# Who multiplies the exponentials of a pair of heads by their inverse sums: ScalarE instead of VectorE, in two hybrid layers

## The chip, the core and the metric

The program runs on one core of one Trainium2 chip. Its five engines work side by side and meet by semaphores: TensorE (PE: matrix products and transposes into PSUM), VectorE (DVE), ScalarE (ACT), GpSimd (POOL) and SyncE (SP, which only starts the transfers of the weights). The metric is the time of the kernel on the device in microseconds; lower is better.

## What is computed

Two blocks follow one another. The first is a transformer block with native sparse attention, windowed attention, a gated MLP and a gate at its end. The second puts 16 learned tokens ahead of the 512 (T = 528) and runs two hybrid layers. Each has an attention with 8 heads of 64 dimensions whose keys an indexer selects, a multiscale pool beside it, and gates that merge them:

```python
s = einsum('bqhd,bkd->bqhk', q_idx, k_idx)
score = where(visible, einsum('bqhk,bqh->bqk', relu(s), w_idx * idx_scale), -1e30)
_, sel = top_k(score, 128)
logits = where(valid, einsum('bqhd,bqkd->bqhk', q, k[sel]) * 64**-0.5, -1e30)
p = softmax(logits, axis=-1)
attn = einsum('bqhk,bqkd->bqhd', p, v[sel])
y_a = (attn * silu(gate_a)) @ w_a
y_b = (pool(u_b) * silu(gate_b)) @ w_b
x = x + (sigmoid(merge_a) * y_a + sigmoid(merge_b) * y_b) @ w_out
```

The change is in p: the exponentials of a row are divided by their sum.

## The kernel before

All that is large is float32, split into a high and a low part: GpSimd rounds a weight tile of 128 x 1024 to its high part (line 704) and subtracts it for the low one (line 708), and TensorE makes three products for each product of the reference (line 844). A unit is one such weight tile: 8 chunks x 3 products x one or two spans of tokens. The weights come by SyncE's queue, one unit ahead of the splitting.

The hybrid layer l is planned by `plan2(l)`. Its queries are cut into tiles: tile 0 is the 16 learned tokens, tiles 1 to 4 have 128 queries each. Tile j sees the first 16 + 128 j keys (144, 272, 400, 528). Heads go in pairs (4 pairs for a tile), and a pair of a tile has one slot. The first hybrid layer has tiles 0 to 4, so 20 pairs and slots; the last layer needs no output for the learned tokens, and has 16. `plan["units"]` gives each slot one or two projection units (ga, gb, ub, mg) that are independent of attention and lie between its steps; `plan["side"]` gives it index products, rounds of the selection (MAX8 and MATCH_REPLACE8, lines 2569 and 2570) and the mask `keep` of a later tile; `plan["mixed"]` gives some slots a product of the pool (line 1285). The engines' programs are written out by hand in that order; each engine executes its own in order.

A pair k goes through these steps:
- TensorE: `qk(k)`, scores of both heads into PSUM (line 1350), two slots ahead of its own slot k.
- VectorE: `masked(k)`, adds the mask, takes the row maximum, writes one of three pairs of rows of `probs2` (line 2670), then the negated maxima (line 2674). In slot k-2.
- ScalarE: `exped2(k)`, Exp in place with the row sum (line 1983; an ACTIVATE with bias and scale from columns of SBUF, and a read of the accumulator, for each head). In slot k-2, behind the slot's copies of transposes and its first units.
- VectorE: `weighted(k)`, inverse of the sums (line 2683), the 16 first keys' columns of both heads into `first_probs` (line 2684), and for tiles 1 to 4 the other columns, one multiplication by a column for each head, in place (line 2689). In slot k-1, behind `masked(k+1)` and the gating of pair k-2 (line 2701). Its last instruction raises `weighted2`.
- TensorE: `transpose(turn)`, transposes of at most two key blocks into bank X (lines 1400, 1403 and 863). A pair has one turn for tiles 0 and 1, two for tiles 2 and 3, three for tile 4. Ahead of the first it waits for `weighted2` of the pair. In slot k, behind `qk(k+2)` and the products of the last turn of pair k-1.
- ScalarE: `turned_out2(turn)`, copies the transposes to `pts` (line 2000).
- TensorE: `weigh(turn)`, products with the values (lines 1433, 1428); at the first turn it also waits until VectorE has gated the pair before (line 2701).
- VectorE gates the output (line 2701), ScalarE rounds it (line 2007), VectorE subtracts (line 2709).

Within a slot TensorE does: `qk`, the products of the last turn of the slot before, then transposes, a unit, the next transposes and products, further units; a unit of a slot with index products comes last, with those between its chunks. ScalarE does in the same slot: the rounding of pair s-2, `turned_out2`, the eviction of a unit behind each (lines 1955 to 1961, PSUM to SBUF, through a Tanh for gates), the cast of the pool branch (line 1935), `exped2(s+2)`, further units, and the ReLU of index products (line 1972). What goes ahead of slot 0 stands in `lead`, `lead_act` and `lead_dve`.

Of the kernel before, what the change touches and what calls it, by code (L numbers as in the profile page):

```python
# [16 lines left out]
ALU = mybir.AluOpType  # L17
# [6 lines left out]
META = 16  # L24
# [68 lines left out]
class Tally:  # L93
# [22 lines left out]
    def at(self, name, key):  # L116
        if self.known is None:
            return self.sem(name), 1
        value, loop = self.known.events[name, key]
        if loop is not None:  # L120
            gain = self.known.gains[name, loop]
            if loop == self.loop:
                value = value + self.i * gain
            else:
                value = value + (self.known.trips[loop] - 1) * gain
        return self.sem(name), value
# [14 lines left out]
def build(nc, io, known):  # L141

    ctx = ExitStack()
    with ctx:
# [294 lines left out]
        def rows2(j):  # L439
            return (0, META) if j == 0 else (META + (j - 1) * P, P)  # L440
# [44 lines left out]
        def plan2(l):  # L485
# [7 lines left out]
            if l < LAYERS - 1:  # L493
                lead = lead_act = lead_dve = rest + named("ga0 ga1 ga2") + score_first + named("ga3") + [("weighted", 0)]
                units = ["mg0", "gb0", "ub0 mg1", "mg2", "mg3", "mg4", "mg5", "mg6", "mg7", "mg8", "mg9", "mg12",
                         "gb1", "ub1", "mg13", "gb2", "ub2", "mg14", "gb3 ub3", "mg15", "mg10 mg11"]
                mixed = {3: 0, 14: 1, 17: 2, 19: 3}
                spans = [(2, 0, 3), (3, 3, 8), (4, 8, 14)]
            else:
                two, picks = side_steps(2)[0:HEADS // 2], side_steps(2)[HEADS // 2:]  # L500
                ga, mg = named("ga0 ga1 ga2 ga3"), named("mg0 mg1 mg2 mg3")
                indexed = two[1:3] + mg[0:1] + two[3:] + mg[1:]
                lead = ga[0:2] + two[0:1] + ga[2:3] + score_first + ga[3:] + indexed
                lead_act = ga[0:2] + two[0:1] + ga[2:] + score_first + indexed
                lead_dve = rest + ga[0:2] + score_first + two[0:1] + ga[2:3] + [("weighted", 0)] + ga[3:] + two[1:] + picks
                units = ["gb0", "ub0", "mg4", "mg5", "mg6", "mg7", "mg8", "mg9", "mg12", "gb1", "ub1", "mg13",
                         "gb2 ub2", "mg14", "gb3 ub3", "mg15", "mg10 mg11"]
                mixed = {2: 0, 11: 1, 13: 2, 15: 3}
                spans = [(3, 0, 5), (4, 5, 10)]
# [81 lines left out]
        def probs_of(k, r):  # L591
            return probs2[:, 2 * (k % 3) + r, :]
# [245 lines left out]
        def _(pe):  # L838
# [387 lines left out]
            for l in range(LAYERS):  # L1226
# [162 lines left out]
                def transpose(turn):  # L1389

                    k, b = turns[turn]
                    j = pairs[k][0]
                    m = rows2(j)[1]
                    if b == 0:
                        pe.wait_ge(*at("weighted2", (l, k, 1)))
                    pe.wait_ge(*(at("turned_out2", (l, turn - 1)) if turn else at("rq", l)))
                    for e in range(b, min(b + 2, j + 1)):
                        k0, kn = rows2(e)
                        if e == 0 and j == 0:
                            mm = pe.matmul(X[0:2 * META, 0, 0:m], first_probs(k)[0:m], ident[0:m, 0:m], start=True, stop=True)  # L1400
                            continue
                        if e == 0:
                            pe.transpose(X[:, 0, 0:m], first_operand(k), ident)
                            continue
                        for r in range(2):
                            c0 = turned_col(b, e, m) + r * m
                            mm = turned(X[0:kn, 0, c0:c0 + m], probs_of(k, r)[0:m, k0:k0 + kn], kn, ident[0:m, 0:m])
                    mm.then_inc(*tick("turned2", (l, turn)))
# [112 lines left out]
        def _(act):  # L1521
# [323 lines left out]
            for l in range(LAYERS):  # L1845
# [129 lines left out]
                def exped2(k):  # L1975
                    j, pair = pairs[k]
                    m, n = rows2(j)[1], seen2(j)
                    act.wait_ge(*at("neg_max2", (l, k)))
                    for r in range(2):
                        pr = probs_of(k, r)[0:m, 0:n]  # L1980
                        st = stats2(k, m)[:, :, r:r + 1]
                        h = 2 * pair + r
                        act.activation(pr, pr, ACT.Exp, bias=st[:, 1, :], scale=rq[0:m, 0, j, h:h + 1],
                                       accum_out=st[:, 2, :]).then_inc(*tick("exped2", (l, k, r)))

                def turned_out2(turn):
                    k, b = plan["turns"][turn]
                    j = pairs[k][0]
                    m = rows2(j)[1]
                    act.wait_ge(*at("turned2", (l, turn)))  # L1990
                    if turn >= 2:
                        act.wait_ge(*at("weighed2", (l, turn - 2)))
                    c0_, c1 = 0, turned_col(b, min(b + 2, j + 1) - 1, m) + 2 * m
                    if b == 0:

                        c1 = 3 * m
                    if j == 0:
                        ins = act.copy(pts[0:2 * META, turn % 2, 0:m], X[0:2 * META, 0, 0:m])
                    else:
                        ins = act.copy(pts[:, turn % 2, c0_:c1], X[:, 0, c0_:c1])  # L2000
                    ins.then_inc(*tick("turned_out2", (l, turn)))
# [15 lines left out]
                for kind, what in plan["lead_act"]:  # L2017
                    if kind == "index":
                        index(*what)
                    elif kind == "qk":  # L2020
                        exped2(what)
                    elif kind in ("ga", "mg"):
                        fill((kind, what))
                        if (kind, what) == ("ga", 0):
                            act.wait_ge(*at("q_squares", (l, 7)))
                            for j in plan["tiles"]:
                                m = rows2(j)[1]
                                ins = act.activation(rq[0:m, 2, j, :], X[0:m, 0, j * 8:j * 8 + 8], ACT.Sqrt,
                                                     bias=eps_tok[0:m, j:j + 1], scale=1.0 / HD)
                            ins.then_inc(*tick("rq_rms", l))  # L2030
# [6 lines left out]
                for s in range(plan["slots"]):  # L2037
                    if s >= 2:
                        a_high(s - 2)
                    spacers = list(plan["units"][s])  # L2040
                    indices = [what for kind, what in plan["side"][s] if kind == "index"]
                    woven = spacers.pop() if indices else None
                    turn0 = last_turn[s - 1] + 1 if s else 0
                    for turn in range(turn0, last_turn[s] + 1):
                        turned_out2(turn)
                        if spacers:
                            fill(spacers.pop(0))
                        if turn == turn0 and s - 1 in plan["mixed"]:
                            fill(("pm", plan["mixed"][s - 1]))
                    if s + 2 < plan["slots"]:  # L2050
                        exped2(s + 2)
                    for f in spacers:
                        fill(f)
                    for what in indices:
                        index(*what)
                    if woven:
                        fill(woven)
# [25 lines left out]
        def _(dve):  # L2083
# [382 lines left out]
            for l in range(LAYERS):  # L2466
# [211 lines left out]
                def weighted(k):  # L2678
                    j, pair = pairs[k]
                    m, n = rows2(j)[1], seen2(j)  # L2680
                    st = stats2(k, m)
                    dve.wait_ge(*at("exped2", (l, k, 1)))
                    chain(dve.reciprocal(st[:, 3, 0:2], st[:, 2, 0:2]))
                    ins = dve.tensor_tensor(first_probs(k)[0:m].rearrange("p (r c) -> p r c", r=2),
                                            probs2[0:m, 2 * (k % 3):2 * (k % 3) + 2, 0:META],
                                            st[:, 3, 0:2].unsqueeze(2).to_broadcast([m, 2, META]), ALU.mult)
                    for r in range(2 if j else 0):
                        pr = probs_of(k, r)[0:m, META:n]
                        ins = dve.tensor_scalar(pr, pr, st[:, 3, r:r + 1], None, ALU.mult)
                    ins.then_inc(*tick("weighted2", (l, k, 1)))  # L2690

                def gate_out(k):

# [212 lines left out]
```

## Time and profile before

| | us |
|---|---|
| median of 3 runs | 1535.16 (1532.74 to 1535.86) |
| the profiled execution | 1529.96, its span 1528.2 |
| TensorE matmuls busy | 1474.9 (97%) |
| GpSimd busy | 974.2 (64%) |
| VectorE busy | 935.7 (61%) |
| ScalarE busy | 548.9 (36%) |
| slots of the first hybrid layer | about 815 to 1037 |
| lead and slots of the last layer | about 1210 to 1435 |

The times count from the start of the span. An engine can be busy and still not set the time: what counts is the idle time of the engine on which the end depends, and what ended it. Matmuls are pipelined, so that each row's duration overlaps that of the next; two starts give the rate. The granted clock is TensorE's, as a share of 2.4 GHz.

### The profile page before, as it was taken

The numbers are of one execution on the slowest core, as the hardware profiler recorded it, in microseconds if no ns is written. First come the engines' busy times: TensorE is split into PE (matmuls) and PEld (weight loads), VectorE is DVE, ScalarE is ACT, GpSimd is POOL, SyncE is SP. The second block draws the span as 40 slices with busy tenths as digits, with TensorE's granted clock in tenths as the row PEclk, the third lists the DMA queues.
The fourth block names the chain that finished last, engine by engine and source line by source line (L and its number), as shares of the span: only waits on it lengthen the run. The fifth ranks groups of instructions, "written<-read, shape, count | busy, mean of one in ns | idle before, by whom it ended". The sixth has DMA issues, their size and how long they took to land.

```text
span 1528.2 us, 24064 instructions
## 1 busy us (share of the span) xinstructions
PE 1474.9 (97%) x8440; PEld 1193.9 (78%) x8440; DVE 935.7 (61%) x1970; ACT 548.9 (36%) x1253; POOL 974.2 (64%) x1496
## 2 busy tenths in 40 slices
PE   8998998999999999999989999999998999999999
PEld 7776556678777778877989888899996877678777
DVE  7875764676676640037785989644458689774341
ACT  5346664433333310035465343331135523333100
POOL 7533434555665688875886545558889765356795
PEclk9999999999999999999999999999999999999999
DMA  7211000222222332332232211123222221121323
GB/s 260 74 43 42 15 29 28 69 83 96 92 87 95 96 98 95 97 97 74 86 100 82 70 56 60 52 70 119 83 98 84 97 84 56 42 70 56 98 96 110
DMA packets 39694, 123.75 MB, mean 81 GB/s; under 512 B 5680, under 2 KB 8624, under 8 KB 38832
## 3 DMA queue, kind: packets, MB, share of 16 engines
q1 hardware_dynamic: 36912, 114.84, 22.9%
q10 hardware_dynamic: 2688, 7.66, 1.6%
q8 instruction: 60, 0.98, 0.3%
q14 instruction: 34, 0.28, 0.1%
HBM read 118.18 MB, written 4.26 MB: 80 GB/s over the span
## 4 chain that ended last, share of the span: by engine, by line
PE 78%; DVE 13%; POOL 3%; issue 3%; ACT 2%; DMA 1%; SPq 0%; POOLq 0%; DVEq 0%; ACTq 0%
PE ps L844 62%; PE ps L1350 3%; PE ps L863 2%; PE ps L857 2%; DVE score L2570 2%; DVE score L2569 2%; PE ps L968 2%; POOL wlo L708 2%; PE ps L1433 2%; PE ps L1053 2%; POOL whi L704 1%; PE ps L1428 1%; DVE probs L2591 1%; DVE hl L2502 1%; POOL wlo L821 1%
## 5 line engine op out<-in xcount | busy, mean ns | idle before, releaser
L844 PE MATMUL ps<-hh,whi 128*128 128x512 f32 (+1 forms) x1448 | 514.6, 355 | 5.2 <-DVE hl L2358 1.7
L844 PE MATMUL ps<-hl,whi 128*128 128x512 f32 (+1 forms) x1448 | 501.6, 346 | 0.0
L844 PE MATMUL ps<-hh,wlo 128*128 128x512 f32 (+1 forms) x1448 | 500.5, 346 | 0.0
L704 POOL TENSOR_SCALAR whi<-raw 128x256 fp32r<-128x256 f32 x564 | 262.9, 492 | 324.6 <-PE ps L844 321.8
L708 POOL TENSOR_TENSOR wlo<-raw,whi 128x256 fp32r<-128x256 f32 x564 | 440.2, 811 | 11.8
L844 PEld LDWEIGHTS ps<-hh,whi 128*128 128x128 f32 x1448 | 272.6, 188 | 65.5 <-issue 18.0
L844 PEld LDWEIGHTS ps<-hh,wlo 128*128 128x128 f32 x1448 | 272.8, 188 | 34.9
L844 PEld LDWEIGHTS ps<-hl,whi 128*128 128x128 f32 x1448 | 272.7, 188 | 31.8 <-issue 1.0
L801 POOL TENSOR_TENSOR wlo<-raw,whi 128x256 fp32r<-128x256 f32 x160 | 134.8, 873 | 92.7 <-ACT whi L1737 92.7
L844 PE MATMUL ps<-plain_high,whi 128*128 128x264 f32 (+2 forms) x232 | 74.0, 319 | 6.6 <-POOL wlo L708 6.3
L844 PE MATMUL ps<-plain_high,wlo 128*128 128x264 f32 (+2 forms) x232 | 72.0, 311 | 0.0
L844 PE MATMUL ps<-plain_low,whi 128*128 128x264 f32 (+2 forms) x232 | 72.0, 310 | 0.0
L844 PE MATMUL ps<-acth,whi 128*128 128x512 f32 x176 | 69.6, 396 | 2.0 <-POOL wlo L708 2.0
L1957 ACT ACTIVATE merge<-ps 128x264 f32<-128x264 f32 (+1 forms) x48 | 22.1, 460 | 131.9 <-PE ps L844 131.9
L844 PE MATMUL ps<-actl,whi 128*128 128x512 f32 x176 | 69.4, 394 | 0.0
L844 PE MATMUL ps<-acth,wlo 128*128 128x512 f32 x176 | 69.4, 394 | 0.0
L2124 DVE TENSOR_TENSOR tmp<-tmp 128x512 f32<-128x512 f32 x12 | 10.2, 853 | 90.1 <-ACT tmp L1775 90.0
L1737 ACT ACTIVATE whi<-raw 128x1024 fp32r<-128x1024 f32 x40 | 42.1, 1053 | 52.7 <-PE ps L844 52.7
L2569 DVE MAX8 score<-score 128x8 f32<-128x272 f32 (+3 forms) x100 | 56.6, 566 | 2.8
L2384 DVE TENSOR_TENSOR tmp<-ps,rstd 128x512 f32<-128x512 f32 x22 | 15.2, 692 | 67.0 <-PE ps L844 67.0
L2570 DVE MATCH_REPLACE8 score<-score 128x272 f32<-128x272 f32 (+3 forms) x100 | 54.8, 548 | 0.0
L1674 ACT COPY pts<-ps 128x512 f32<-128x512 f32 (+1 forms) x62 | 33.1, 544 | 54.9 <-PE ps L863 54.4
(383 smaller groups left out, 2702.9 us busy)
## 6 DMA issues: line engine op xcount, KB each, us to landing
raw<-in_w SPq DMA_DIRECT2D x196, 512.0 KB, 3.5
kept<-x ACTq DMA_DIRECT2D x2, 1056.0 KB, 6.0
x<-kept ACTq DMA_DIRECT2D x2, 1056.0 KB, 7.1
raw<-in_w SPq DMA_DIRECT2D x16, 128.0 KB, 2.7
out<-x SPq DMA_DIRECT2D x8, 256.0 KB, 4.5
raw<-in_w SPq DMA_DIRECT2D x6, 256.0 KB, 3.2
raw<-in_w SPq DMA_DIRECT2D x4, 384.0 KB, 3.2
x<-in_x SPq DMA_DIRECT2D x2, 512.0 KB, 8.0
```

The costliest lines, as they stand in the source:

```text
L704: ins = pool.tensor_scalar(whi[s][:, c:c + PIECE], raw[s][:, c:c + PIECE], 1.0, 0.0, ALU.mult, ALU.add)
L708: ins = pool.tensor_tensor(wlo[s][:, c:c + PIECE], raw[s][:, c:c + PIECE], whi[s][:, c:c + PIECE].bitcast(F32), ALU.subtract)
L801: ins = pool.tensor_tensor(wlo[s][:, c:c + PIECE], raw[s][:, c:c + PIECE], whi[s][:, c:c + PIECE].bitcast(F32), ALU.subtract)
L844: mm = pe.matmul(out, lhs, rhs, start=start and n == 0, stop=stop and n == 2)
L857: mm = pe.matmul(out, extra_part(n, w, k), a, start=k == 0 and t == 0, stop=k == DC - 1 and t == 2)
L863: return pe.transpose(out, rows, id_)
L968: pe.matmul(score_bank(r)[:, 0:nk], q1[half * HD:(half + 1) * HD, c, t * P:(t + 1) * P], keys, start=True, stop=True).then_inc(*tick("scor ...
L1350: mm = pe.matmul(ps[0:m, mine[0] % 2 if n <= 512 else a // TH, 0:w], lhs, rhs[:, a:a + w], start=True, stop=True)
L1674: act.copy(pts[0:P if kind == "cmp" else kn, turn % 2, 0:wide_], bank[0:P if kind == "cmp" else kn, 0:wide_]).then_inc(*tick("turned_out", ...
L1737: act.activation(whi[s][:], raw[s][:], ACT.Copy).then_inc(ty.sem("weight_high"), 1)
L2569: chain(dve.max(top8, sc))
L2570: chain(dve.match_replace(out=sc, in_to_replace=top8, in_values=sc, imm_value=-3e38))
```

## The change

In both hybrid layers the multiplications of the columns beyond the first 16 go to ScalarE, as ACTIVATE Copy with the inverse sums as a scale column. VectorE makes only the inverse and the first keys' columns and raises `weighted2`. ScalarE has a new step `weighted2(k)`, in slot k-1 behind `exped2(k+1)` and ahead of the slot's further units and ReLUs. It waits for VectorE's `weighted2`; its second instruction raises `exped2`, and TensorE's transposes of tiles 1 to 4 wait for that. Tile 0 has no such columns and is as it was. In the last layer's lead the step of pair 0 comes behind both `exped2` of the lead. In the first hybrid layer `lead_act` is the list of all engines and held that entry already; pair 0 is tile 0 there, and the step returns at once.

```diff
-                lead_act = ga[0:2] + two[0:1] + ga[2:] + score_first + indexed
+                lead_act = ga[0:2] + two[0:1] + ga[2:] + score_first + [("weighted", 0)] + indexed
...
                     if b == 0:
-                        pe.wait_ge(*at("weighted2", (l, k, 1)))
+                        pe.wait_ge(*(at("exped2", (l, k, "weighted")) if j else at("weighted2", (l, k))))
...
+                def weighted2(k):
+
+                    j, pair = pairs[k]
+                    m, n = rows2(j)[1], seen2(j)
+                    if j == 0:
+                        return
+                    act.wait_ge(*at("weighted2", (l, k)))
+                    for r in range(2):
+                        pr = probs_of(k, r)[0:m, META:n]
+                        ins = act.activation(pr, pr, ACT.Copy, scale=stats2(k, m)[:, 3, r:r + 1])
+                    ins.then_inc(*tick("exped2", (l, k, "weighted")))
...
+                    elif kind == "weighted":
+                        weighted2(what)
...
                     if s + 2 < plan["slots"]:
                         exped2(s + 2)
+                    if s + 1 < plan["slots"]:
+                        weighted2(s + 1)
                     for f in spacers:
...
-                    for r in range(2 if j else 0):
-                        pr = probs_of(k, r)[0:m, META:n]
-                        ins = dve.tensor_scalar(pr, pr, st[:, 3, r:r + 1], None, ALU.mult)
-                    ins.then_inc(*tick("weighted2", (l, k, 1)))
+                    ins.then_inc(*tick("weighted2", (l, k)))
```

## Rows read from the trace of the kernel before

**Rows 1.** The page, part 1: busy us, share of the span, instructions.
```profile
PE 1474.9 (97%) x8440; PEld 1193.9 (78%) x8440; DVE 935.7 (61%) x1970; ACT 548.9 (36%) x1253; POOL 974.2 (64%) x1496
```
**Rows 2.** Windows: stretch, length, busy us by engine, granted clock, DMA share, GB/s.
```profile
815.00:1037.00 222.00, 220.37 (x1744) 194.61 (x1743) 157.10 (x437) 79.54 (x230) 123.75 (x208) 1.00 0.20 63
1137.00:1235.00 98.00, 93.09 (x464) 74.81 (x464) 69.76 (x100) 55.12 (x112) 79.72 (x116) 1.00 0.28 92
1235.00:1440.00 205.00, 198.39 (x1091) 149.14 (x1090) 142.61 (x373) 63.43 (x157) 114.23 (x192) 0.98 0.20 66
```
**Rows 3.** Timeline of TensorE: start, us, operation, [idle before, releaser].
```profile
903.40 0.44 PE L1433 MATMUL ps<-pts,v 128*64 128x128 f32 x4 [0.89 <-DVE score L2701]
...
1173.11 0.50 PE L844 MATMUL ps<-plain_high,whi 128*128 128x512 f32 x1 [1.99 <-POOL wlo L708]
...
1287.80 0.73 PE L1350 MATMUL ps<-kT,q 64*128 64x272 f32 x4 [0.72 <-DVE x L2647]
...
1301.74 0.55 PE L1433 MATMUL ps<-pts,v 128*64 128x128 f32 x4 [2.83 <-DVE score L2701]
```
**Rows 4.** Windows of 2 us behind 1302 (1304 to 1308 reads 0.50 too).
```profile
1302.00:1304.00 2.00, 2.00 (x11) 1.37 (x9) 0.71 (x3) 0.82 (x4) 0.00 (x0) 0.50 0.27 109
...
1308.00:1310.00 2.00, 2.00 (x11) 1.45 (x12) 0.00 (x0) 0.51 (x2) 0.00 (x0) 0.81 0.00 0
```
**Rows 5.** Lines by form, VectorE, 815 to 1440: busy us, mean ns.
```profile
L2689 DVE TENSOR_SCALAR probs<-probs,small 128x512 f32<-128x512 f32 x16 | 7.0, 477 | 0.0
L2689 DVE TENSOR_SCALAR probs<-probs,small 128x256 f32<-128x256 f32 x16 | 6.7, 462 | 0.0
...
L2689 DVE TENSOR_SCALAR probs<-probs,small 128x384 f32<-128x384 f32 x16 | 6.5, 447 | 0.0
...
L2689 DVE TENSOR_SCALAR probs<-probs,small 128x128 f32<-128x128 f32 x16 | 5.8, 407 | 0.0
```
**Rows 6.** Timeline of VectorE near 1301.
```profile
1295.88 0.96 DVE L2689 TENSOR_SCALAR probs<-probs,small 128x256 f32<-128x256 f32 x2
...
1301.40 0.29 DVE L2701 SCALAR_TENSOR_TENSOR score<-ps,sila 128x128 f32<-128x128 f32 x1
```
**Rows 7.** Lines by form, ScalarE, 700 to 1528: busy us, mean ns.
```profile
L1983 ACT ACTIVATE probs<-probs,small,score 128x528 f32<-128x528 f32 x16 | 13.1, 826 | 0.0
...
L1823 ACT ACTIVATE plain_high<-x,lvec 128x528 fp32r<-128x528 f32 x16 | 11.8, 737 | 37.5 <-DVE x L2776 35.9 <-DVE x L2456 1.6
...
L1868 ACT ACTIVATE hh<-probs 128x528 fp32r<-128x528 f32 x16 | 10.3, 646 | 9.5 <-DVE probs L2496 9.1
...
L1983 ACT ACTIVATE probs<-probs,small,score 128x144 f32<-128x144 f32 x16 | 8.0, 501 | 4.5 <-DVE small L2674 4.5
...
L1960 ACT ACT_TABLE_LOAD x4 | 5.1, 1283 | 0.1
```
**Rows 8.** Timeline of ScalarE: the first, one whole and the last pair.
```profile
878.86 0.19 ACT L1983 ACTIVATION_READ_ACCUMULATOR probs<-probs,small,score 128x1 f32 x1
...
1332.07 0.60 ACT L1957 ACTIVATE merge<-ps 128x512 f32<-128x512 f32 x1 [5.10 <-PE ps L844]
1332.57 0.37 ACT L2000 COPY pts<-ps 128x256 f32<-128x256 f32 x1
...
1334.15 0.19 ACT L1983 ACTIVATION_READ_ACCUMULATOR probs<-probs,small,score 128x1 f32 x1
1334.24 0.29 ACT L2007 CAST ah<-score 128x128 fp32r<-128x128 f32 x1
...
1411.40 0.31 ACT L2007 CAST ah<-score 128x128 fp32r<-128x128 f32 x1
```
**Rows 9.** Timeline of TensorE: the first transposes of the same three pairs.
```profile
878.18 0.27 PE L1403 MATMUL ps<-const,score 128*128 128x128 f32 x1
...
1334.21 0.33 PE L1403 MATMUL ps<-const,score 128*128 128x128 f32 x1
...
1411.94 0.33 PE L1403 MATMUL ps<-const,score 128*128 128x128 f32 x1
```

## The prediction

> **What bounds the kernel now.** I read the page first, then the busy times by stretch, the waits of TensorE, the rows of VectorE and ScalarE by shape, and last the timeline slot by slot. The page has TensorE busy for 97% of the span and ScalarE for 36% [rows 1]. The change touches two stretches: the attention slots of the first hybrid layer (815 to 1037 us) and of the last one (1235 to 1440 us). TensorE is busy for 220.4 of 222 us in the first and 198.4 of 205 in the second; VectorE has 157 and 143 us there, ScalarE only 80 and 63 [rows 2]. So TensorE sets the time, and another engine counts only where TensorE waits for it. The waits that VectorE causes in the slots, and that a lighter VectorE can take away, are few: 0.89 us at 903.40, 0.72 at 1287.80, 2.83 at 1301.74 [rows 3]. (One more, at 1256, has a long selection by VectorE before it, which began at 1235 when TensorE's scores allowed it; no removed work lies between. It stays.) The 2.83 us have a second price. Behind them the granted clock reads 0.50 in three slices of 2 us and 0.81 in the next [rows 4], where 0.50 is 1.2 GHz and 1.00 is 2.4: 3 x 1.0 + 0.38 = 3.4 us of work lost.
>
> **What is removed.** VectorE loses 64 multiplications: 16 of each width, 5.8 + 6.7 + 6.5 + 7.0 = 26.0 us busy [rows 5]. From 1264.5 to 1301.4 VectorE is busy without a gap, and in that time it multiplies four pairs (0.47, 0.48, 0.61 and 0.96 us, the last one shown [rows 6]), 2.5 us in all. By 1287 it is 1.56 us ahead, more than the 0.72 us for which TensorE waited there; by 1301 it is 2.5 us ahead, and TensorE will come later itself (below). I take all three waits as gone: 0.89 + 0.72 + 2.83 = 4.4 us, and with the long one the fall of the clock, 3.4 us. Together 7.8 us back. What is late next in those slots is ScalarE, which is the change's other side.
>
> **What is added: the price of a pair.** ScalarE gets 64 ACTIVATEs, Copy with a scale that is a column of SBUF, 128 partitions x 128 to 512. The nearest row is the same form at 528 elements, 737 ns (line 1823). The slope comes from two widths of the Exp, (826 - 501) / (528 - 144) = 0.846 ns an element [rows 7]. So one takes 0.40, 0.51, 0.615 and 0.72 us at widths 128, 256, 384, 512. Two that follow one another overlap by 0.10: a 0.60 us eviction starts at 1332.07, the next instruction at 1332.57 [rows 8]. A pair then takes twice one less 0.10: 0.70, 0.91, 1.13, 1.35 us. From below: if the column costs nothing, the row without one (line 1868, 646 ns at 528) makes each pair 0.18 us cheaper [rows 7]. From above: the Exp of the same width has two columns of SBUF and takes 0.09 us more, 0.18 for a pair [rows 7]. I take the middle, the row of the very form.
>
> Outside, one page differs a little. The Trainium skill, "ScalarE: Activation LUTs", section "What ACT_TABLE_LOAD costs", has 186 ns + 0.833 ns an element, 93 ns more for a pointer operand, and 93 ns of overlap. By that a pair would be an estimated 0.68 to 1.32 us, and the sum below 0.6 us less. This trace has no Copy of these widths from SBUF, so the case decides nothing yet.
>
> **Where it lies.** Busy time on ScalarE would be free; its place is not. In slot s ScalarE copies out the transposes, evicts the projection unit, runs the two Exps of pair s+2, and only then, new, multiplies pair s+1. TensorE ends that unit at the same moment at which ScalarE starts to evict it, then has only the scores of pair s+3 (line 1350) and the last products of pair s (lines 1433 and 1428) before it must transpose pair s+1. Before, that pair had long been scaled by VectorE. The wait on TensorE stands ahead of the transposes, and the next unit of 24 or 48 matmuls is queued behind it. Nothing covers the wait.
>
> One slot in full, the last layer's pair 8 of width 384. The second Exp's accumulator read starts at 1334.15, and the instruction behind it at 1334.24, 0.10 later [rows 8]. There the pair of multiplications goes in. It ends at 1334.25 + 1.13, and TensorE starts 0.05 us after a release (VectorE ended at 1301.40 + 0.29, TensorE started at 1301.74 [rows 3, 6]): 1335.43. TensorE began these transposes at 1334.21 [rows 9]. Wait: 1.22 us. ScalarE's chain in the slot hangs on the eviction that waited 5.10 us for TensorE, so a later TensorE moves both, and the waits of the slots add.
>
> The same subtraction for all 32 pairs with such multiplications, each from its own two rows (first and last shown [rows 8, 9]; in the last pair of a layer no Exp comes ahead, and the multiplications follow the last copy of the transposes):
> First hybrid layer, pairs 5 to 19: 1.53 (878.86 + 0.10 + 0.70 + 0.05 - 878.18), 0.78, 0.99, 1.21, 0, 0.57, 0.79, 1.00, 1.05, 0.72, 0, 1.79, 1.36, 1.38, 0.86. Sum 14.0. Pair 4 has over 7 us of room.
> Last layer, pairs 2 to 15: 0.78, 0.40, 1.97, 0.88, 0, 0.99, 1.22, 0.99, 1.30, 0.94, 0, 1.41, 1.41, 0.86 (1411.40 + 1.35 + 0.05 - 1411.94). Sum 13.2. Pairs 0 and 1 have over 6 us of room. The 1.97 is 2.22 by the raw rows, less 0.97 because ScalarE's cast of the pool branch (1288.65) need not wait for VectorE and can follow the eviction at 1287.68, plus 0.72 because TensorE doesn't wait there either.
> In all 27.2 us in 25 waits, 1.1 us each. The zeros are pairs whose transposes come behind index scores, or behind a pool mix and the scores of a wide pair.
>
> Edits at nothing: the early multiplication of pair 0 on ScalarE (0.7 us at 1230, ahead of ReLUs that VectorE takes 2 us later); ScalarE's wait for the inverse (VectorE makes it behind one gate product and two small operations after the row maxima, 0.8 us, while the two Exps of the other pair take 1.0 to 1.7 us with their reads; if VectorE were later, the difference would add); the DMA queues, which no moved step touches; the weight splitting of GpSimd, for which TensorE doesn't wait in these slots. After a stop the first matmuls may start slower; I leave that at 0, at most 0.1 us each.
>
> **Sum.** +27.2 - 4.4 - 3.4 = +19.4 us. The profiled execution took 1529.96 us (1528.2 span and 1.8 around it) and would take 1549.4. The median of the runs is 1535.16, 5.2 above the profiled one; on it the sum gives 1554.6, and I forecast 1555. Its own range: pairs 0.18 us cheaper in 25 waits give +14.9, that is 1550; pairs 0.18 dearer (4.5) and slower restarts (2.5) give +26.4, 1561.5.
>
> **Rivals.**
> A. The clock gives way. TensorE would stop for 1.1 us in almost every slot, and a fall costs 3.4 us [rows 4]. Falls in eight of the 25 slots would be 27 us more: 1582. Against it: between 1137 and 1235 TensorE idled 4.9 of 98 us, once for 1.99, with the clock at 1.00 [rows 2, 3]; no new stop is longer than that. The Trainium skill, "TensorE: Matmul & The Clock Gate", section "A second HAM failure mode: psum-queue depth-cycling", speaks for it: frequent small idles between groups of matmuls can make the clock swing between its levels. By that rule the time would be near this rival's.
> B. Faster: VectorE sets the pace of the slots, not TensorE. Then ScalarE's extra work lies under waits that are there anyway, and 7.8 us come back: 1527. For it: VectorE is busy for 70% of both stretches [rows 2], and the late waits at 1287 and 1301 are its own [rows 3]. It decides if the 25 waits come to less than 7.8 us, 0.31 each in place of 1.09, that is if ScalarE's pair were ready 0.8 us earlier than its rows allow. Against it: the three waits above are all that TensorE spends on VectorE in slots with removed work ahead of them.
> C. Half hidden: ScalarE pulls the pair ahead in many slots, or multiplies faster than any of its rows. 13.6 us of waits, less 7.8: 1541.
> D. The added Copy brings table loads, two a slot at 1.28 us each [rows 7], some 75 us: 1610. Against it: Exp, Tanh, ReLU and copies already follow one another in these slots without a load.
>
> **How the numbers follow.** Forecast 0.78, A 0.07, B 0.06, C 0.07, D 0.02. What this kernel's measurement can tell from no change is about 0.2%, 3 us. B holds the faster cases (0.05) and some of no change; no change at all 0.03 with the edge of C; slower 0.92. The range 1546 to 1565 takes the forecast's own, 4 us below for part of C, and 3.5 above for one fall of the clock.
>
> **What would show it.** In the changed profile: TensorE's transposes (lines 1403 and 863) idle before them in some 25 places, released by ScalarE's new line, 0.4 to 2 us each, 27 us in sum; pairs of ACTIVATEs of 0.40 to 0.72 us; VectorE 26 us less busy; no waits at the places of [rows 3] in the slots, and no slices at 0.50 near 1302. It is wrong if the transposes don't wait, if ScalarE's new pair stands ahead of the Exps, or if the granted clock falls in many slots.

## The result, and the profile after

The changed kernel takes 1552.78 us (median of 4 runs, 1551.54 to 1557.17) against 1534.66 for the kernel before (4 runs): ratio 1.0118 [1.0097, 1.0138], 18.1 us slower. I had forecast 1555, 20 us slower than the median of then. In a second comparison (below, with 15 runs of the kernel before) the same kernel was 22.4 us slower. The profiled execution took 1557.17 us, its span 1555.4.

The page after, busy times and the chain's shares by engine:

```profile
PE 1485.3 (95%) x8440; PEld 1200.1 (77%) x8440; DVE 916.2 (59%) x1906; ACT 577.9 (37%) x1317; POOL 972.0 (62%) x1496
...
PE 80%; ACT 5%; DVE 5%; POOL 5%; issue 3%; DMA 1%; SPq 0%; POOLq 0%; DVEq 0%; ACTq 0%
```

Against [rows 1], ScalarE has 29.0 us more work, VectorE 19.5 less. No engine is near TensorE, yet the time rose. So place is the suspect, not load; run 1 below tests it. The windows after (stretch, length, busy us by engine, clock, DMA share, GB/s), first the two stretches that answer to [rows 2], then small ones that are used further down:

```profile
815.00:1050.00 235.00, 221.94 (x1722) 194.44 (x1722) 152.70 (x416) 97.82 (x271) 123.29 (x208) 0.99 0.19 59
1250.00:1460.00 210.00, 196.47 (x1091) 147.12 (x1089) 138.02 (x349) 80.73 (x200) 113.74 (x189) 1.00 0.19 58
910.00:912.00 2.00, 0.65 (x4) 0.41 (x5) 1.72 (x5) 1.39 (x4) 1.92 (x4) 0.97 0.00 0
912.00:914.00 2.00, 2.00 (x10) 1.11 (x10) 0.00 (x0) 1.38 (x4) 1.02 (x2) 0.50 0.01 4
914.00:916.00 2.00, 2.00 (x9) 1.14 (x9) 0.00 (x0) 0.99 (x4) 0.00 (x0) 0.50 0.80 260
916.00:918.00 2.00, 2.00 (x10) 2.00 (x10) 1.21 (x2) 1.11 (x2) 0.00 (x0) 0.50 0.01 2
...
1310.00:1312.00 2.00, 0.58 (x6) 0.30 (x2) 1.90 (x6) 2.00 (x7) 1.92 (x5) 1.00 0.00 0
```

In the first stretch TensorE was idle for 1.6 of 222 us before; now it is idle for 13.1 of 235. What ended the idle time is in the waits of TensorE (released engine, tile and line; releaser: us in total, times, longest), the first hybrid layer ahead of the gap and the last one behind it:

```profile
PE ps L1403 <- ACT probs L1995: 12.5, 13, 1.7
PE ps L863 <- ACT pts L2012: 0.6, 1, 0.6
...
PE ps L1403 <- ACT probs L1995: 12.0, 12, 1.8
PE ps L844 <- ACT merge L1957: 0.8, 1, 0.8
PE ps L1350 <- DVE small L2686: 0.8, 1, 0.8
```

L1995 is ScalarE's new multiplication: 25 waits, 24.5 us, and their sizes repeat within 0.01 us in the profile of run 5. The other waits are those of before, except one: the wait at 1256 was 1.43 us and is 0.79 now (1277). VectorE's three waits of [rows 3] are gone. The new multiplications by shape (busy us, mean ns of one):

```profile
L1995 ACT ACTIVATE probs<-probs,small 128x512 f32<-128x512 f32 x16 | 10.6, 716 | 0.0
...
L1995 ACT ACTIVATE probs<-probs,small 128x384 f32<-128x384 f32 x16 | 8.9, 606 | 0.0
...
L1995 ACT ACTIVATE probs<-probs,small 128x256 f32<-128x256 f32 x16 | 7.2, 498 | 0.0
...
L1995 ACT ACTIVATE probs<-probs,small 128x128 f32<-128x128 f32 x16 | 5.4, 388 | 0.0
```

And the slot that the prediction worked out in full, the last layer's pair 8, now on ScalarE (timeline: start, us, operation, [idle before, releaser]):

```profile
1351.29 0.60 ACT L1957 ACTIVATE merge<-ps 128x512 f32<-128x512 f32 x1 [5.11 <-PE ps L844]
...
1353.36 0.19 ACT L1983 ACTIVATION_READ_ACCUMULATOR probs<-probs,small,score 128x1 f32 x1
1353.45 1.11 ACT L1995 ACTIVATE probs<-probs,small 128x384 f32<-128x384 f32 x2
1354.46 0.29 ACT L2019 CAST ah<-score 128x128 fp32r<-128x128 f32 x1
```

TensorE's timeline after: the first and the longest of its new waits, two that follow one another in narrow slots, the one at 910 with its neighbour, that of pair 8, and the last:

```profile
884.84 0.33 PE L1403 MATMUL ps<-const,score 128*128 128x128 f32 x1 [1.34 <-ACT probs L1995]
893.28 0.33 PE L1403 MATMUL ps<-const,score 128*128 128x128 f32 x1 [0.59 <-ACT probs L1995]
901.93 0.33 PE L1403 MATMUL ps<-const,score 128*128 128x128 f32 x1 [0.81 <-ACT probs L1995]
...
910.78 0.33 PE L1403 MATMUL ps<-const,score 128*128 128x128 f32 x1 [1.02 <-ACT probs L1995]
...
911.90 0.69 PE L863 MATMUL ps<-const,probs 128*128 128x128 f32 x2 [0.57 <-ACT pts L2012]
...
1312.39 0.33 PE L1403 MATMUL ps<-const,score 128*128 128x128 f32 x1 [1.82 <-ACT probs L1995]
...
1354.62 0.33 PE L1403 MATMUL ps<-const,score 128*128 128x128 f32 x1 [1.12 <-ACT probs L1995]
...
1439.16 0.33 PE L1403 MATMUL ps<-const,score 128*128 128x128 f32 x1 [0.79 <-ACT probs L1995]
```

The slot of pair 8 reads as the prediction has it: an eviction that waited 5.11 us for TensorE, the Exps, the multiplications at once behind the second accumulator read, and TensorE's transposes 0.06 us after their end (1353.45 + 1.11). I had 1.22 us for this wait; it is 1.12. The last row to read is VectorE's, at the place of the old wait of 2.83:

```profile
1320.36 0.44 DVE L2686 CUSTOM_DVE_ANT_0 probs<-ps,keep 128x272 f32<-128x272 f32 x1 [1.33 <-PE ps L1350]
```

VectorE now waits for TensorE where TensorE waited for VectorE.

### The profile page after: what moved, and what is told of

The parts are those of the page before. It is cut to its first block, busy times and chain, and to the rows that moved or that the text cites. A ratio compares the mean times of both kernels' runs of the same rounds, so it can differ in the third digit from the quotient of the medians.

```text
span 1555.4 us, 24064 instructions
## 1 busy us (share of the span) xinstructions
PE 1485.3 (95%) x8440; PEld 1200.1 (77%) x8440; DVE 916.2 (59%) x1906; ACT 577.9 (37%) x1317; POOL 972.0 (62%) x1496
## 4 chain that ended last, share of the span: by engine, by line
PE 80%; ACT 5%; DVE 5%; POOL 5%; issue 3%; DMA 1%; SPq 0%; POOLq 0%; DVEq 0%; ACTq 0%
PE ps L844 66%; POOL wlo L708 2%; PE ps L863 2%; PE ps L1350 2%; PE ps L857 2%; ACT probs L1983 2%; POOL whi L704 2%; PE ps L968 2%; PE ps L1053 2%; ACT probs L1995 1%; PE ps L1433 1%; PE ps L1403 1%; POOL wlo L821 1%; DVE score L2586 1%; PE ps L989 1%
## 5 line engine op out<-in xcount | busy, mean ns | idle before, releaser
L1957 ACT ACTIVATE merge<-ps 128x264 f32<-128x264 f32 (+1 forms) x48 | 22.1, 460 | 133.7 <-PE ps L844 133.7
```

## The experiments

Theory 1 is the prediction's: the place of ScalarE's pair behind two Exps costs the time. Its terms were 27.2 us of waits, less 4.4 and 3.4 us for VectorE's waits and a fall of the clock. The rivals are on the sizes: that the relief of VectorE is smaller, that the clock is not the change's doing, that load and not place counts. Each time is compared with the kernel before on the same chip. A difference in us is taken from the ratio (ratio less 1, times the median of before); the plain difference of medians is up to 1.1 us away from it, and is named where that matters.

**1. Place: the multiplications ahead of the slot's Exps.**

```diff
+                    if s + 1 < plan["slots"]:
+                        weighted2(s + 1)
                     if s + 2 < plan["slots"]:
                         exped2(s + 2)
-                    if s + 1 < plan["slots"]:
-                        weighted2(s + 1)
```

> The changed kernel with one edit: in each slot ScalarE multiplies pair s+1 ahead of the two Exps of pair s+2, not behind them. Theory 1 (place): the 24.5 us of waits come from standing behind the Exps. The pair is then ready 1.0 to 1.7 us sooner; of 25 waits about 4 stay (0.3 to 0.8 us, the last pair of each layer among them), 2.6 us in sum, and the 4.4 us of waits on VectorE and the fall of the clock near 1302 (3.4 us) stay away in large part. Time 4 to 5 us below the kernel before, some 1530. Rival (load): ScalarE's 29 us more work delays evictions or the copies of transposes wherever it stands; then at least 10 us over before, 1545 or more. Rival (no relief): place explains the waits but the lighter VectorE gives nothing; 1536 to 1538.

Measured: 1535.42 us, ratio 1.0015 [1.0001, 1.0029] to before (1532.67, 23 runs). Its waits of TensorE over both layers:

```profile
PE ps L1403 <- ACT probs L1995: 2.6, 4, 0.8
PE ps L863 <- ACT pts L2012: 2.3, 2, 1.2
```

The same load on ScalarE, two calls exchanged, and 24.5 us of waits become 2.6. So place is what costs. It is no gain, though, where I had expected 4 to 5 us. The Exps are now later by a pair, and what stands behind them on ScalarE is later too, above all the copies of the second transposes of a slot: the two waits for copies below were 0.57 us each before, and the third, on the gating, is what is left of the 2.83.

```profile
906.09 0.44 PE L863 MATMUL ps<-const,probs 128*128 128x128 f32 x2 [1.21 <-ACT pts L2012]
...
1303.31 0.44 PE L863 MATMUL ps<-const,probs 128*128 128x128 f32 x2 [1.05 <-ACT pts L2012]
1304.81 0.44 PE L1433 MATMUL ps<-pts,v 128*64 128x128 f32 x4 [1.06 <-DVE score L2714]
```

All of TensorE's waits in the slots of both layers come to 7.1 us here and to 7.0 us before (26.4 in the changed kernel). The 2.3 us by which this kernel is slower are not in its profile, and stay open.

**2. The relief alone: the kernel before, without VectorE's 64 multiplications.**

```diff
-                    for r in range(2 if j else 0):
-                        pr = probs_of(k, r)[0:m, META:n]
-                        ins = dve.tensor_scalar(pr, pr, st[:, 3, r:r + 1], None, ALU.mult)
```

> The kernel before without the 64 multiplications of the columns beyond the first 16: no engine multiplies them, so that part of the computation is left out. It gives the value of a lighter VectorE alone. Theory 1: the waits of 0.89, 0.72 and 2.83 us go (at most 1 us stays, since TensorE comes sooner too) and with them the fall of the clock near 1302: 6 to 8 us below before, 1527 to 1529. Rival (relief is worth nothing, the waits went only because TensorE itself came later): within 1 us of before.

Measured: 1529.72 us, ratio 0.998 [0.9968, 0.9992]: 3.0 us faster, between my 6 to 8 and the rival's 1. The waits of 0.89 and 0.72 are gone, the one of 2.83 is not:

```profile
1302.47 0.69 PE L1433 MATMUL ps<-pts,v 128*64 128x128 f32 x4 [1.97 <-DVE score L2698]
```

VectorE comes as early as its 2.5 us of missing work let me expect: counted from the layer's first transposes (1252.00 before, 1255.18 here), it starts this gating 2.45 us sooner (1301.40 before, 1302.13 here). But TensorE, freed of waits ahead of it, is at the same point 1.59 us sooner. So the wait is only 0.86 us shorter. The clock fell behind it as before (0.50 from 1304 to 1308).

**3. The cover: VectorE multiplies as before, ahead of its signal, and ScalarE multiplies by a column of ones.**

```diff
+                    for r in range(2 if j else 0):
+                        pr = probs_of(k, r)[0:m, META:n]
+                        dve.tensor_scalar(pr, pr, st[:, 3, r:r + 1], None, ALU.mult)
...
-                        ins = act.activation(pr, pr, ACT.Copy, scale=stats2(k, m)[:, 3, r:r + 1])
+                        ins = act.activation(pr, pr, ACT.Copy, scale=ones[0:m, 0:1])
```

> The changed kernel, but VectorE makes its 64 multiplications as before (ahead of its signal) and ScalarE makes its own by a column of ones. ScalarE's cost without VectorE's relief. By the prediction's books the 7.8 us come from the lighter VectorE, so they would be missing: 1560. Rival (cover): the waits that ScalarE adds ahead of those places make TensorE 3 to 4 us later, so that VectorE, as late as before, is in time anyway: within 1.5 us of the changed kernel, 1552 to 1554.

Measured: 1556.03 us, ratio 1.0158 [1.0139, 1.0176], +24.2. Its waits in the last layer:

```profile
PE ps L1403 <- ACT probs L1995: 12.0, 12, 1.8
PE ps L1350 <- DVE small L2686: 1.4, 1, 1.4
PE ps L844 <- ACT merge L1957: 0.8, 1, 0.8
```

The time lies between the two expectations and decides nothing; the trace does. There is no wait at the places of 0.89, 0.72 and 2.83, though VectorE has all its work. They are covered because TensorE stops for ScalarE earlier in each slot. What a lighter VectorE is worth in the changed kernel is the difference from run 5: 1.8 us by the ratios (24.2 - 22.4), 0.9 by the medians, which the intervals don't resolve; 0.6 of it is in the trace, the wait at 1256 (1.4 here, 0.8 with the lighter VectorE).

**4. The last layer alone** (the first keeps VectorE's multiplications).

```diff
-                        pe.wait_ge(*(at("exped2", (l, k, "weighted")) if j else at("weighted2", (l, k))))
+                        pe.wait_ge(*(at("exped2", (l, k, "weighted")) if j and l == 1 else at("weighted2", (l, k))))
...
-                    if j == 0:
+                    if j == 0 or l != 1:
...
+                    for r in range(2 if j and l != 1 else 0):
+                        pr = probs_of(k, r)[0:m, META:n]
+                        ins = dve.tensor_scalar(pr, pr, st[:, 3, r:r + 1], None, ALU.mult)
```

> The change in the last layer alone; the first hybrid layer is as before. By the two traces the last layer's part is 12.0 us of waits less 3.6 and 0.6 on VectorE and 3.4 of the clock, +4.3 us: 1539. Rival (parts don't add, for instance since the clock falls at another place): 1534 or 1545.

Measured: 1539.57 us, ratio 1.0047 [1.003, 1.0064], +7.2 (freed of the clock as in run 5, +9.5), with the 12 waits of 12.0 us in the last layer and none on ScalarE's pair in the first. That is 2.9 us above the +4.3 expected; the 1539 us were met from a base 2 us lower. Of the 2.9, 1.7 us are a fall of the clock at 1292 in this profile, where I had counted on none.

**5. The changed kernel again**, unedited, beside more runs of the kernel before.

> The changed kernel again, unedited, beside the runs of the others. The traces, with the slices of low clock taken off, give +22.2 us between the first transposes of the first hybrid layer and the last ones of the last; the first four runs gave +18.1. Theory 1 (the clock's falls are spread at random over every run of either kernel, some 7 to 10 us in a run): +20 to +23. Theory 2 (the kernel before loses more by the clock, since it always falls near 1302, and the change ends that): +17 to +19.

Measured: 1555.18 us (4 runs) against 1532.27 (15 runs), ratio 1.0146 [1.0131, 1.0162], +22.4. The forecast gain from the clock is not there. The mean granted clock of the kernel before was 0.9937 over 23 runs and 0.9945 over 15; the changed kernel's was 0.9952 and 0.9948 over 4 each. With 1 less the mean clock as the lost share, that is 9.7 and 8.5 us lost in the mean run of before, 7.4 and 8.2 after. Freed of this, the means of the runs are 1523.7 before and 1546.3 after: +22.6.

This subtraction is coarse, since a fall costs nothing where TensorE would have waited anyway. One at 1195 in the changed kernel's profile shows it. Before, TensorE waited for VectorE behind the same stretch; after, the slow clock fills that wait:

```profile
1180.42 0.52 PE L1350 MATMUL ps<-kiT,qi 64*128 64x144 f32 x4 [1.45 <-DVE qi L2597]
```

The same matmul after, and the one that starts the stretch:

```profile
1194.34 0.50 PE L844 MATMUL ps<-plain_high,whi 128*128 128x512 f32 x1 [1.99 <-POOL wlo L708]
1201.68 0.52 PE L1350 MATMUL ps<-kiT,qi 64*128 64x144 f32 x4
```

The two kernels are 21.23 us apart ahead of the fall (1173.11 [rows 3], 1194.34) and 21.26 behind it; one at 778 is the same. A count without this flaw follows one matmul through both profiles, as all have the same 8440 in the same order. The changed kernel is 5.2 us late at pair 4's first transposes (870.71, 875.87), mostly by falls near 100 and 123, and 27.2 us late at its last matmul. That leaves 22.0 us from there on, with nothing subtracted. Run 5 has 3.8 and 25.8, again 22.0.

**6. The first layer alone.** The edit is that of run 4 with layer 0 in the place of 1.

> The change in the first hybrid layer alone. By the traces +12.7 us: 13 waits of 12.5 us in sum ahead of the transposes there, less the 0.89 us on VectorE, and nothing in the last layer. With the last layer's part (+7 to +9 us) it should give the whole change. Rival (the layers lean on each other): under 10 or over 15.

Measured: 1549.26 us, ratio 1.0112 [1.0096, 1.0127], +17.1, its clock at a mean of 0.9915; freed of the clock as above, +12.1. Its waits of TensorE, both layers:

```profile
PE ps L1403 <- ACT probs L1995: 12.5, 13, 1.7
...
PE ps L1433 <- DVE score L2717: 2.9, 1, 2.9
PE ps L1350 <- DVE small L2686: 1.4, 1, 1.4
...
PE ps L1350 <- DVE x L2663: 0.7, 1, 0.7
```

With the last layer as before, its three waits on VectorE are back in full (2.9, 1.4, 0.7), some 20 us later. A lighter VectorE in the first layer does nothing for them. By time the rival's range is hit (over 15), not my +12.7, but not because the layers lean on each other: I had left out the fall of the clock at 912, which costs 3.4 us in this profile too, and 12.7 + 3.4 = 16.1. Runs 4 and 6 together give +24.3 against run 5's +22.4, which the intervals don't tell apart.

**7. An earlier place, for few pairs:** ScalarE multiplies only pairs 0 to 5 of the last layer, and does so ahead of the cast of the pool branch and of the Exps, or behind the ReLUs in slots with index products. VectorE makes all others (the conditions are those of run 4, with `by_act` in the place of the layer).

```diff
+        def by_act(l, k):
+            return l == LAYERS - 1 and k <= 5
...
+                        if turn == last_turn[s] and s + 1 < plan["slots"] and not indices:
+                            weighted2(s + 1)
                         if turn == turn0 and s - 1 in plan["mixed"]:
...
-                    if s + 1 < plan["slots"]:
-                        weighted2(s + 1)
                     for f in spacers:
                         fill(f)
                     for what in indices:
                         index(*what)
+                    if s + 1 < plan["slots"] and indices:
+                        weighted2(s + 1)
```

> ScalarE multiplies only the last layer's pairs 0 to 5, the ones behind whose selection VectorE is late, ahead of the slot's pool cast and Exps (in the slot with index products behind its ReLUs); VectorE multiplies all others. No wait on ScalarE's pair before a transpose; the last layer gains what it gains without any scaling up to there, some 3 us; 2 to 3.5 us below before. Rival: VectorE's late work is on the path anyway and ScalarE's copies of transposes come late behind the pair, as in e1: no difference.

Measured: 1529.1 us (11 runs) against 1532.27, ratio 0.9986 [0.9977, 0.9995]: 2.1 us faster than the kernel before (3.2 by the medians), and the fastest of those that leave nothing out. TensorE waits nowhere for ScalarE's pair. The rest is where run 2 left it, a chain in which one engine's relief is passed to the next:

```profile
1298.91 0.44 PE L867 MATMUL ps<-const,probs 128*128 128x128 f32 x2 [1.05 <-ACT pts L2016]
1300.42 0.70 PE L1437 MATMUL ps<-pts,v 128*64 128x128 f32 x4 [1.07 <-DVE score L2723]
```

The 2.83 us became 1.07 on VectorE, and 0.57 on ScalarE's copy became 1.05. All waits in the slots are 3.7 us, against 7.0 before; but 0.7 of the difference stands in the first layer, which is as before here: its wait of 0.89 on VectorE reads 0.22 in this run and in run 4, so that wait varies by itself.

**8. The cost doubled: ScalarE multiplies each pair twice**, the second time by ones.

```diff
-                        ins = act.activation(pr, pr, ACT.Copy, scale=stats2(k, m)[:, 3, r:r + 1])
+                        act.activation(pr, pr, ACT.Copy, scale=stats2(k, m)[:, 3, r:r + 1])\
+                            .then_inc(*tick("exped2", (l, k, "scaled", r)))
+                    act.wait_ge(*at("exped2", (l, k, "scaled", 1)))
+                    for r in range(2):
+                        pr = probs_of(k, r)[0:m, META:n]
+                        ins = act.activation(pr, pr, ACT.Copy, scale=ones[0:m, 0:1])
```

> The changed kernel, but ScalarE multiplies each pair twice, the second time by a column of ones and only when the first is done. If nothing covers its place, every one of the 25 waits grows by a whole pair, 0.73, 0.95, 1.16 or 1.37 us by width, and two of the four pairs without a wait get one: 28 us more, about 1579. If the waits have cover beside the Exps, less than half of that.

Measured, one execution: 1604.93 us, 49.8 above run 5. The waits, first layer and last:

```profile
PE ps L1403 <- ACT probs L2000: 26.4, 13, 3.1
...
PE ps L1403 <- ACT probs L2000: 25.6, 13, 2.8
```

52.0 us in 26 waits, 27.5 more than with one pair: this part is as expected, but for one new wait in place of two. The other half is the clock. The windows of the two layers' slots:

```profile
820.00:1090.00 270.00, 241.97 (x1811) 214.18 (x1810) 149.93 (x408) 110.54 (x293) 132.21 (x222) 0.95 0.18 59
1290.00:1510.00 220.00, 191.52 (x1013) 142.28 (x1012) 123.01 (x306) 91.11 (x213) 101.40 (x169) 0.93 0.16 51
```

0.05 x 270 + 0.07 x 220 = 28.9 us lost here, where the kernel with one pair has 0.99 and 1.00. Slice by slice over the whole profile it is 34.1 us against run 5's 10.3, so 27.5 + 23.8 = 51.3 for the 49.8 measured. So rival A's mechanism exists, at stops of 2.0 us a slot in the mean. With stops of 1.0 us there is one fall in these slots, the one at 912.

## Why the prediction was right, and where it was lucky

- **TensorE waits for ScalarE in some 25 places:** shown. 25 waits, and the four later pairs that I had at zero have none. The sum is 24.5 us, not 27.2: 12.5 in the first layer where I had 14.0, and 12.0 in the last where I had 13.2. Each wait was forecast 0.1 too long in the mean: 0.15 to 0.19 in the first waits of each layer (1.53, measured 1.34), 0.07 to 0.11 in the later ones; one, the last layer's pair 5, was forecast 0.09 too short. Pair 8 shows why: the multiplications start 0.09 after the read, end at 1354.56, and TensorE starts 0.06 later, all as forecast, but TensorE comes to the wait at 1353.50, 0.14 after the read's start, where it was 0.06 before [rows 8, 9]. So 0.08 of the 0.10 us is TensorE's own later arrival, which is told below.
- **The price of a pair:** 0.70, 0.91, 1.13 and 1.35 us were forecast; a pair of 384 lasts 1.11, and twice the single durations less 0.10 gives 0.68, 0.90, 1.11 and 1.33. The slope taken from two Exps was a good guide. What the prediction quoted of the Trainium skill ("ScalarE: Activation LUTs", section "What ACT_TABLE_LOAD costs") gives 0.68 to 1.32, and the trace agrees with it slightly better than with my interpolation, which is within 0.02 us too. Its rule makes a single instruction 386 ns at width 128 and 706 at 512; measured are 388 and 716.
- **The waits add up through the slots:** shown. From the first transposes of pair 4 to those of pair 19, the first hybrid layer takes 144.3 us before and 160.3 after; less the 3.4 us of slow clock at 910, that is +12.7. In the last layer, pair 0 to pair 15, it is 159.9 less 3.4 against 165.9: +9.4. Together 22.1, where the count by one matmul gives 22.0. Runs 6 and 4 have the two layers apart, freed of the clock: +12.1 and +9.5.
- **A stop costs more than its wait:** I set slower restarts at 0, at most 0.1 us each. In the narrow slots the first transposes of pairs 6 and 7 lie 8.65 us apart (893.28, 901.93), of which 0.81 is the wait, against 7.62 before: 0.22 more. The balance over both layers is 24.5 - 4.4 - 0.6 = 19.5 of waits against the 22.1, so 2.6 us, 0.1 each. To leave the term out did no harm, though, and to add its 2.5 us to my 27.2 would have been wrong: a TensorE that restarts slower reaches the next wait later and waits less there, as in pair 8. Waits and restarts together are 24.5 + 2.6 = 27.1 us.
- **4.4 us back from a lighter VectorE:** the waits are gone, the reason was wrong. They go with VectorE's full work too (run 3), since TensorE comes later by itself; alone, without the stops, the relief is 3.0 us (run 2). Because stops and relief hit the same slots, the sum is right by cover. And the 0.89 us among them is 0.2 in runs 4 and 7, whose first layer is unchanged: it was read from one execution.
- **3.4 us back from the clock:** failed as a step. The fall near 1302 goes with the old wait: it stands in four of the five profiles whose last layer keeps that wait in whole or in part (before, runs 2, 6 and 7; not run 1, with 1.06 us left). It is in neither profile of the changed kernel, where the clock stays at 1.00 in 1310 to 1312 though TensorE is busy for only 0.58 of 2 us. (Runs 3 and 4 still have half of it, at 1309 and 1292.) What I left out is that the stops can bring a fall of their own. There is one of the same size at 912 to 918, behind the waits of 1.02 and 0.57 us, in this profile and in those of runs 5 and 6 (run 3 has half of it, at 908 to 914), and in none of the kernel before or of runs 1, 2, 4 and 7. The recorded clocks point the same way. The last layer's change alone loses 3.0 us less to the clock in the mean run than before (run 4: 6.7 against 9.7), the first layer's alone 4.7 us more (run 6: 13.2 against 8.5). These means scatter: run 1 loses 9.7 us, as before, though its one profile has neither fall. So the new fall takes what the old one gives, and the term should have been 0. Why the clock falls at 912 and not behind the longer wait of 1.82 us is not shown.
- **Luck in the sum:** with 27.1 for 27.2, what was wrong in +19.4 is the clock's 3.4 us and the 0.6 us of the next point: 19.4 + 3.4 - 0.6 = 22.2, where the count by one matmul has 22.0. That the first comparison gave 18.1, and so came nearer to my 19.4, is scatter that no run explains.
- **The wait at 1256 stays:** it fell by 0.64 us, and only with the lighter VectorE (run 3 has 1.4). So removed work does lie ahead of it, against what I wrote. In the last layer VectorE has a single such multiplication ahead of that wait, pair 0's in the lead:

```profile
1229.70 1.50 DVE L2689 TENSOR_SCALAR probs<-probs,small 128x128 f32<-128x128 f32 x2
```

Run 7, where ScalarE makes it, has 0.8 us; run 6, where VectorE does, has 1.4.

- **VectorE 26 us less busy:** it is 19.5. The 26.0 summed the rows of line 2689, which overlap the next rows, and two other groups of the same steps took longer after: 11.0 us against 8.9 (line 2700, 2684 before) and 11.2 against 8.8 (2690, 2674 before). Why those are longer is not shown.
- **B, VectorE sets the pace:** false in the changed kernel. Its wait of 1.33 us at 1320 says the opposite. **D, table loads:** false; the profile has the table loads of before (4 at line 1960), and ScalarE's 29.0 us are the multiplications (32.1 busy by line, overlaps counted twice). **C:** false in this order of calls; run 1, with the pair ahead of the Exps, hides nine tenths of the waits. **A:** one fall of 3.4 us in place of eight, at this size of stop. The rule of the Trainium skill that was named for it ("TensorE: Matmul & The Clock Gate", section "A second HAM failure mode: psum-queue depth-cycling") is borne out in that strength only by run 8, with its longer stops.

What stays open: the +18.1 of the first comparison against +22.4 of the second. Their kernels before differ by 2.4 us in the median, those after by 2.4 the other way; the clock explains part of single runs (1551.54 has 0.999, 1557.17 has 0.992), not the whole.

## What to carry to other kernels

Before work is moved to an idle engine, look at its place in that engine's order: here 36% busy ScalarE cost 22 us because the moved pair stood behind two Exps and ahead of what TensorE needs next. The wait to be expected is the ready time by the engine's own rows, less the time at which the consumer starts today, and these waits add when the producer's chain starts from the consumer. Relief of another engine in the same slots must not be added beside it: count it once the new stops are in. If the change is to remove a fall of the clock, ask also which new stop may bring one, and don't price either from one profile.

## What the runs showed of the hardware

- The granted clock was below 1.00 in every execution of this kernel: a mean of 0.9937 over 23 runs, 9.7 us of 1533. Some falls keep their place from profile to profile (1300 to 1308 in those of before, run 2 and run 7, and at 1320 in run 6, behind waits of 1 to 3 us), others stand in stretches that no edit touches (26, 98, 122, 776, 1192). One costs 1.7 or 3.4 us, or nothing where TensorE would have waited anyway (778 and 1195 after).
- Stops of 1.0 us a slot, mostly 8 to 11 us apart, went with one fall of 3.4 us in the slots, while the mean clock stayed at 0.995; stops of 2.0 us brought it to 0.979 and cost nearly as much again as the added stops themselves (run 8, one execution).
- A Copy from SBUF with a scale column takes ScalarE 388, 498, 606 and 716 ns at 128, 256, 384 and 512 elements. The means of [rows 5], 407 to 477 ns, mislead on VectorE: eight of its 64 rows last 773 to 940 ns, two more 481 and 555. The medians of the single rows are 281, 347, 414 and 477 ns, so ScalarE is 38 to 50% dearer at every width. What lengthens the ten rows is not shown.
